# Modulation in two stages: three quarters and one quarter of the columns instead of two halves

## What was changed

The modulation is split at three quarters of the columns. Sixteen loads of 1.5 MB give shift and scale of k tiles 0 to 11: six rows of sums, in two PSUM banks. Groups 0 and 1 then go over six parts each (parts 0 to 5 and 6 to 11). Beside them go eight loads of 1 MB, each with the last quarter of two rows of ada_w, and their four sums. The buffers of these loads become three of 1.5 MB instead of six of 1 MB. The late sums are transposed ahead of the twelfth part instead of after the last part of the first stage. The weight chunks are issued at other places in the order: group 0's first after load 13, its third and both of group 1's after loads 17, 19 and 21. The number of sum matmuls stays at 128, and the bytes stay the same. Parts from 12 on (the last two of each group) follow as before.

```diff
@@ -51,11 +51,12 @@
 FT_MAIN = 32
 NEG = -1.0e30
 ADA_GATE = 4
-ADA_RING = 6
+ADA_RING = 3
+EARLY_K = 12
 H1_TURNED = (13, 14, 15)
 SPREAD_AT = 12
-ADA_AT = (2, 0, 1, 1, 1, 1, 1, 1)
-FIRST_CHUNKS_AT = (15, 17, 19, 21)
+ADA_AT = (0, 1, 1, 0, 1, 1, 1, 1, 0, 1, 1, 0)
+FIRST_CHUNKS = {13: (0, 0), 15: (0, 1), 17: (0, 2), 19: (1, 0), 21: (1, 1)}
 N_ADA = 3 * D // GW
 REPLACED = -3.4e38
 MASKED = -3.0e38
@@ -70,6 +71,8 @@
 
 IQ_W = (GW + IDX_D + IDX_H) // 2
 
+EARLY_SUMS = [(h // 2, 2 * s + h if h < 2 else s, 0) for s in range(2) for h in range(3)]
+LATE_SUMS = [(2, x, x // 2) for x in range(CK)]
 GROUPS_IN = ([(R_F + GW * q, GW) for q in range(2)] + [(R_Q + GW * q, GW) for q in range(2)]
              + [(R_I + GW * q, GW) for q in range(2)] + [(I_Q + GW + IQ_W, IQ_W), (I_Q + GW, IQ_W), (I_Q, GW)]
              + [(A_Q + GW * q, GW) for q in range(8)]
@@ -117,8 +120,8 @@
     chunks = 0
     groups_before = 0
 
-    def __init__(self, sources, k_tiles, groups, columns=None, halved=False):
-        self.halved = halved
+    def __init__(self, sources, k_tiles, groups, columns=None, early=0):
+        self.early = early
         self.sources, self.cpg, self.groups, self.columns = sources, k_tiles // CK, groups, columns
         self.parts = PARTS * self.cpg
         self.c0, self.g0 = Gemm.chunks, Gemm.groups_before
@@ -135,9 +138,10 @@
         return self.columns[j][1] if self.columns else GW
 
     def part(self, j, n=0):
-        if self.halved and j < 2:
-            half, rest = divmod(n, self.parts // 2)
-            return self.n0 + self.parts * half + self.parts // 2 * j + rest
+        if self.early and j < 2:
+            if n < self.early:
+                return self.n0 + self.early * j + n
+            return self.n0 + 2 * self.early + (self.parts - self.early) * j + n - self.early
         return self.n0 + self.parts * j + n
 
     def last(self, j):
@@ -289,7 +293,7 @@
 
         gate_raw = [proj[:, c, A_Q:A_Q + CK * GW].rearrange("p (k n) -> p k n", k=CK) for c in range(2)]
         lb, lb_cols = proj[:, :, I_Q:I_Q + A_W], cols[:, C_LB:C_LB + 2 * A_W // P].rearrange("p (q c) -> p q c", q=2)
-        ada_raw = [proj[:, t, c:c + 2 * A_W] for t, c in ((0, R_Q), (0, R_I), (1, R_Q), (1, R_I), (1, A_Q), (1, A_V))]
+        ada_raw = [proj[:, t, c:c + 3 * A_W] for t, c in ((0, R_Q), (1, R_Q), (1, A_Q))]
         kc = proj[:, :, R_F:R_F + A_W]
         lf = ka = proj[:, :, A_G:A_G + A_W]
         qa = proj[:, :, R_G:R_G + A_W]
@@ -342,7 +346,7 @@
         ps = [ctx.enter_context(nc.psum_tensor(f"ps{i}", [P, TT, GW], F32)) for i in range(2)]
         pm = [ctx.enter_context(nc.psum_tensor(f"pm{i}", [P, GW], F32)) for i in range(4)]
 
-        mod_sums, mod_turns = (ps[1][:, 1], pm[3]), (ps[1][:, 0], pm[3])
+        mod_sums = (ps[1][:, 0], ps[1][:, 1], pm[3])
 
         w1v = a["w_in"].rearrange("a (c k p) n -> (a c) p k n", k=CK, p=P)
         w2v = a["w_in_2"].rearrange("a (c k p) n -> (a c) p k n", k=CK, p=P)
@@ -350,7 +354,7 @@
         def view(name):
             return a[name].rearrange("a (c k p) n -> (a c) p k n", k=CK, p=P)
 
-        g_in = Gemm([(w1v, 0)], KT, len(GROUPS_IN), GROUPS_IN, halved=True)
+        g_in = Gemm([(w1v, 0)], KT, len(GROUPS_IN), GROUPS_IN, early=EARLY_K // HT)
         g_o = Gemm([(view("w_out"), 0)], KT, 4)
         g_i2 = Gemm([(w2v, 0)], KT, len(GROUPS_I2), GROUPS_I2)
         g_b = Gemm([(view("w_br_hyena_2"), 0), (view("w_br_attn_2"), 0)], KT // 2, 8)
@@ -396,7 +400,7 @@
 
         def stream(sp, gm, beside=None):
 
-            for j in range(2 if gm.halved else 0, gm.groups):
+            for j in range(2 if gm.early else 0, gm.groups):
                 for c in range(gm.cpg):
                     load(sp, gm, j, c)
                 if beside is not None:
@@ -590,19 +594,21 @@
                 nc.tensor.transpose(bank(pe, "w1", "v")[:, 0:EMB], w1_rows[:], ident[0:EMB, 0:EMB]).then_inc(filled, 1)
 
             pe.wait_ge(sig("c_silu"), 1)
-            pe.wait_ge(sig("sums_clear"), 2)
+            pe.wait_ge(sig("sums_clear"), 3)
             def sum_rows(i):
-                half, k = divmod(i, KT)
-                pe.wait_ge(ada_landed[i % ADA_RING], 16 * (i // ADA_RING + 1))
-                for q in range(CK):
-                    m = mm(mod_sums[half][CHUNK // 2 * q:CHUNK // 2 * q + 1, :], c_sig[:, k:k + 1],
-                           ada_raw[i % ADA_RING][:, q * GW:q * GW + GW], start=(k == 0), stop=(k == KT - 1), skip_group_check=True)
+                pe.wait_ge(ada_landed[i % ADA_RING], 16 * sum(1 if k < KT else 2 for k in range(i % ADA_RING, i + 1, ADA_RING)))
+                for x, (b, r, k) in enumerate(EARLY_SUMS if i < KT else LATE_SUMS):
+                    k += i if i < KT else 2 * (i - KT)
+                    m = mm(mod_sums[b][CHUNK // 2 * r:CHUNK // 2 * r + 1, :], c_sig[:, k:k + 1],
+                           ada_raw[i % ADA_RING][:, x * GW:x * GW + GW], start=i in (0, KT), stop=i in (KT - 1, KT + KT // 2 - 1),
+                           skip_group_check=True)
                 m.then_inc(ada_used, 1)
 
-            def turn_sums(half):
-                pe.wait_ge(sig("mod_read"), half + 1)
-                for q in range(CK):
-                    m = nc.tensor.transpose(mod_turns[half][:, q * P:q * P + P], mod_rows[:, half, q * P:q * P + P], ident[:])
+            def turn_sums(late):
+                pe.wait_ge(sig("mod_read"), 3 if late else 2)
+                for x, b in enumerate(mod_sums[2:] if late else mod_sums[:2]):
+                    for q in range(CK):
+                        m = nc.tensor.transpose(b[:, q * P:q * P + P], mod_rows[:, x, q * P:q * P + P], ident[:])
                 m.then_inc(sig("mod_turned"), 1)
 
             for i in range(KT):
@@ -811,22 +817,21 @@
                     turn_unit("h1", hbuf, n + 3)
                 drained(("h1", n))
 
-            left = iter(range(KT, 2 * KT))
+            left = iter(range(KT, KT + KT // 2))
             for j in range(2):
-                for n in range(g_in.parts // 2):
+                for n in range(g_in.early):
                     for i in itertools.islice(left, ADA_AT[g_in.part(j, n)]):
                         sum_rows(i)
                     if j == 1 and n == 0:
                         pe.wait_ge(sig("mod_ready"), 1)
                     if j == 0 and n == 0:
                         pe.wait_ge(sig("lb_read"), 1)
+                    if j == 1 and n == g_in.early - 1:
+                        turn_sums(1)
                     multiply_group(pe, g_in, j, halves, turn_h1 if j == 0 else None, None, ns=(n,))
-            for i in left:
-                sum_rows(i)
-            turn_sums(1)
             for j in range(2):
                 multiply_group(pe, g_in, j, halves, turn_h1 if j == 0 else None, beside if j else None,
-                               ns=range(g_in.parts // 2, g_in.parts))
+                               ns=range(g_in.early, g_in.parts))
             for j in range(2, g_in.groups):
                 multiply_group(pe, g_in, j, halves, None, beside)
             multiply(pe, g_o, halves, made("mix"), beside)
@@ -1225,25 +1230,36 @@
             dve.sem_inc(sig("lb_read"), 1)
             def modulation(half):
 
-                dve.wait_ge(ada_used, KT * (half + 1))
-                v.tensor_copy(mod_rows[:, half], mod_sums[half][:, :]).then_inc(sig("mod_read"), 1)
+                dve.wait_ge(ada_used, KT * (half + 2) // 2)
+                for x, b in enumerate(mod_sums[2:] if half else mod_sums[:2]):
+                    v.tensor_copy(mod_rows[:, x], b[:, :]).then_inc(sig("mod_read"), 1)
                 dve.wait_ge(sig("mod_turned"), half + 1)
-                m, c = (x.rearrange("p (s h q j) -> p s h q j", s=2, h=2, q=2)[:, :, half] for x in (mod_cols[:], cols[:, C_AB:C_AB + 2 * KT]))
-                for s_ in range(2):
-                    turned = mod_turns[half][:, :].rearrange("p (j q r) -> p q j r", j=CK, q=CK)[:, 2 * s_:2 * s_ + 2, :, 0]
-                    link(v.tensor_tensor(m[:, s_], turned, c[:, s_], ALU.add))
-                k = slice(KT // 2 * half, KT // 2 * half + KT // 2)
+                m, c = (x.rearrange("p (s h j) -> p s h j", s=2, j=CK) for x in (mod_cols[:], cols[:, C_AB:C_AB + 2 * KT]))
+                turned = [b[:, :].rearrange("p (j q r) -> p q j r", j=CK, q=CK)[:, :, :, 0] for b in mod_sums]
+                if half:
+                    link(v.tensor_tensor(m[:, :, 3], turned[2][:, 0:2], c[:, :, 3], ALU.add))
+                    link(v.tensor_tensor(m[:, :, 3], turned[2][:, 2:4], m[:, :, 3], ALU.add))
+                else:
+                    for s_ in range(2):
+                        v.tensor_tensor(m[:, s_, 0:2], turned[0][:, 2 * s_:2 * s_ + 2], c[:, s_, 0:2], ALU.add).then_inc(v_chain, 1)
+                        links[0] += 1
+                    link(v.tensor_tensor(m[:, :, 2], turned[1][:, 0:2], c[:, :, 2], ALU.add))
+                k = slice(EARLY_K, KT) if half else slice(0, EARLY_K)
```

(52 more changed lines are left out.)

## What the kernel has to compute

```python
mod = jax.nn.silu(c) @ ada_w[layer] + ada_b[layer]          # ada_w: 2048 x 6144
shift, scale, gate = jnp.split(mod, 3, axis=-1)
h = rms_norm(x, norm_g[layer]) * (1.0 + scale[:, None, :]) + shift[:, None, :]
proj = h @ w_in[layer]                                      # the first large product
...
x = x + gate[:, None, :] * mix
```

## The kernel as it stood

| | before |
|---|---|
| measured, median of 3 | 2020.05 us |
| profiled execution, its own time | 2018.48 us |
| its span in the profile | 2016.7 us |
| mean granted TensorE clock | 0.986 of full |
| TensorE (PE) busy | 1968.1 us, 98% |
| VectorE (DVE) busy | 1276.8 us, 63% |
| ScalarE (ACT) busy | 920.2 us, 46% |
| read from HBM | 403.27 MB, 201 GB/s over the span |

### Its profile

How to read it: one execution, slowest core, us unless ns; L and a number is a source line. 1 busy time by engine, 2 the same in 40 slices (tenths; PEclk the granted TensorE clock), 3 DMA queues, 4 the chain that set the end, 5 groups by cost and what they waited for, 6 DMA issues and landing times.

```text
span 2016.7 us, 23595 instructions
## 1 busy us (share of the span) xinstructions
PE 1968.1 (98%) x9257; PEld 1582.0 (78%) x9257; DVE 1276.8 (63%) x1647; ACT 920.2 (46%) x1213; POOL 386.1 (19%) x588
## 2 busy tenths in 40 slices
PE   5889999999999999999999999999999999999999
PEld 0468887878878878777888888888888888888887
DVE  4367789897666679779865665554555454454443
ACT  2256434556544434455554444544444444443332
POOL 0000008999999920000000000000000000000000
PEclk7989999999999999999999999999999999999999
DMA  9986776655656755454446555555556565656554
GB/s 387 401 269 234 234 244 209 190 181 177 207 185 212 234 171 185 149 165 150 155 152 198 190 185 189 186 189 188 188 188 189 190 192 192 198 178 198 188 190 165
DMA packets 197827, 406.89 MB, mean 202 GB/s; under 512 B 8843, under 2 KB 15060, under 8 KB 197076
## 3 DMA queue, kind: packets, MB, share of 16 engines
q1 hardware_dynamic: 183696, 376.40, 56.3%
q10 hardware_dynamic: 12260, 22.50, 3.4%
q0 software_dynamic: 1760, 6.49, 1.7%
HBM read 403.27 MB, written 2.10 MB: 201 GB/s over the span
## 4 chain that ended last, share of the span: by engine, by line
PE 73%; POOL 19%; DMA 3%; DVE 2%; issue 2%; ACTq 0%; ACT 0%; SPq 0%; POOLq 0%; DVEq 0%
PE ps L464 45%; PE ps L471 22%; POOL proj L2430 17%; PE pm L565 4%; DMA proj<-in_ada_w 2%; POOL h3T L2430 1%; PE pm L577 1%; POOL proj L2409 1%; DMA raw<-in_w_in 0%; DVE raw_lo L431 0%; PE pm L973 0%; PE pm L637 0%; DMA proj<-in_z 0%; PE ps L565 0%; ACTq L1958 0%
## 5 line engine op out<-in xcount | busy, mean ns | idle before, releaser
L431 DVE TENSOR_TENSOR raw_lo<-raw,w_hi 128x1024 fp32r<-128x1024 f32 (+1 forms) x648 | 798.0, 1235 | 542.9 <-ACT w_hi L422 533.5
L422 ACT ACTIVATE w_hi<-raw 128x1024 fp32r<-128x1024 f32 (+1 forms) x648 | 680.4, 1051 | 836.7 <-PE ps L471 748.8
L464 PE MATMUL ps<-w_hi,h_hi 128*128 128x512 f32 (+1 forms) x2332 | 929.5, 399 | 0.7 <-ACT kT L2052 0.7
L464 PE MATMUL ps<-w_hi,h_lo 128*128 128x512 f32 (+1 forms) x2332 | 906.9, 389 | 0.0
L471 PE MATMUL ps<-raw_lo,h_hi 128*128 128x512 f32 (+1 forms) x2332 | 619.8, 388 | 6.1 <-DVE raw_lo L431 6.1
L464 PEld LDWEIGHTS ps<-w_hi,h_hi 128*128 128x128 f32 x2332 | 441.1, 189 | 100.6 <-issue 10.2
L471 PEld LDWEIGHTS ps<-raw_lo,h_hi 128*128 128x128 f32 x2332 | 435.8, 188 | 98.4 <-DVE raw_lo L431 8.7
L464 PEld LDWEIGHTS ps<-w_hi,h_lo 128*128 128x128 f32 x2332 | 441.3, 189 | 89.9 <-issue 4.6
L2430 POOL TENSOR_TENSOR proj<-proj 128x128 f32<-128x128 f32 x264 | 181.4, 692 | 12.9
L2430 POOL TENSOR_TENSOR proj<-proj,w1T 128x128 f32<-128x128 f32 x165 | 107.1, 657 | 11.6 <-DMA proj<-in_z 4.4
L464 PE MATMUL ps<-w_hi,hid_hi 128*128 128x512 f32 x256 | 100.0, 391 | 0.0
(11 more groups left out here) (342 smaller groups left out, 1119.1 us busy)
## 6 DMA issues: line engine op xcount, KB each, us to landing
raw<-in_w_in SPq DMA_DIRECT2D x136, 1024.0 KB, 5.3
raw<-in_w_ffn_gate SPq DMA_DIRECT2D x44, 1024.0 KB, 5.2
raw<-in_w_ffn_up SPq DMA_DIRECT2D x44, 1024.0 KB, 5.2
raw<-in_w_ffn_down SPq DMA_DIRECT2D x44, 1024.0 KB, 5.1
proj<-in_ada_w SPq DMA_DIRECT2D x32, 1024.0 KB, 14.0
raw<-in_w_out SPq DMA_DIRECT2D x32, 1024.0 KB, 5.1
proj<-in_ada_w ACTq DMA_DIRECT2D x16, 1024.0 KB, 6.8
raw<-in_w_br_hyena SPq DMA_DIRECT2D x8, 1024.0 KB, 5.0
```

The costliest lines, as they stand in the source:

```text
L422: nc.scalar.activation(w_hi[:, p % HRING, :, 0:gm.width(j)], raw[:, k % RING, e:e + HT, 0:gm.width(j)], ACT.Copy).then_inc(hi_done, 1)
L431: nc.vector.tensor_tensor(raw_lo[:, k % RING, e:e + HT, 0:gm.width(j)], raw[:, k % RING, e:e + HT, 0:gm.width(j)], w_hi[:, p % HRING, :, 0 ...
L464: nc.tensor.matmul(ps[pair][:, t, 0:gm.width(j)], l[:, tok], hi[:, i, 0:gm.width(j)], start=(k == 0 and l is x_hi), stop=False)
```

## Measured

The edit hardly moved the run time (+0.35%).

The changed kernel takes 2027.14 us (median of 5 runs, 2025.37 to 2029.13) against 2019.42 us (median of 5, 2019.15 to 2020.16): a ratio of 1.0035, 95% interval 1.0025 to 1.0046. The profiled execution took 2025.37 us, its span is 2023.6 us, 6.9 us more than before. Traffic is the same (403.27 MB read from HBM), and TensorE's busy time grew by only 2.0 us, from 1968.1 to 1970.1: most of the 6.9 us is time in which TensorE waited.

What follows compares the result with a forecast made beforehand. Transfers were taken to bound the kernel until about 96 us, then TensorE. Start near 84 us, 45.9 us of work and a 1 to 2 us gap put part 12 near 131.5, about 6.5 us later: 2026.5 us, range 2021.5 to 2032.

Steps and rivals of the forecast that it cites:

- Bytes set the start: Early loads: 24 MB instead of 16 plus a 1 MB weight chunk; sixteenth load lands 9 x 2.57 = 23 us later.
- the modulation's chain: Last early sums to first h tile: 6.2 us before, about 1.5 us longer, about 1 us back from earlier weight halves.
- the 24: First product: TensorE's start was put 24 us later than in the kernel before.
- the 84: First product: TensorE was to start near 84 us, after sums ending near 77.
- the prediction's other way: Early loads: longer rows beat 408 GB/s, chain hidden, start near 78 us, 2019 us; faster by over 0.2% had chance 0.08.
- TensorE's work from the start to part 12: First product to part 12: parts, sums, transposed units and low clock, 32.6 + 9.5 + 2.2 + 1.6 = 45.9 us.
- a gap of 1 to 2 us: Ahead of the twelfth part: the late modulation, turned there, should leave TensorE this gap.
- The first part at the lower clock: First part after TensorE's start: some 1.6 us for running at the lower clock.
- From there on nothing changes: From part 12 on: hardly a wait, so what is gained or lost by then reaches the end unchanged.
- a loss of 6.5 us: At part 12: begins near 131.5 us against 125.14, about 6.5 us net lost.

## Looking back

### Why the prediction was right, and where it missed

**The main cause.** The kernel became 7.7 us slower (2019.4 to 2027.1 us) because the first product of the w_in projection waits for the modulation of twelve k tiles instead of eight. 8 MB of modulation matrix and a 1 MB weight chunk more are loaded ahead of the last of these sums, at 408 to 411 GB/s, nearly the rate of before (402 to 408). The first product begins at 82.6 us instead of 62.4, 20.2 us later. Closing the hole between the two modulations gave back 15.7 us, and 2.4 us more were lost behind that: 6.9 us between the profiled spans. With each of the sixteen early loads cut from 1.5 to 1 MB and TensorE's work unchanged (k tiles 8 to 11 then got the wrong shift and scale), in the six 1 MB buffers of the kernel before, the first product began at 63.3 us and the kernel took 2006.0 us. So these 8 MB are worth about 20 us of the time.

**Bytes set the start: right.** The prediction counted nine megabytes at 2.57 us, 23 us later for the sixteenth load; its sums ended 22.4 us later (75.3 against 52.9). With one weight chunk issued behind the last early load instead of ahead, the start came 2.35 us earlier, about the price of one megabyte. The start was forecast near 84 us and was 82.6. The last sums ended 1.7 us sooner than taken (77), and the modulation's chain, sums to first h tile, measured 6.0 us against 6.7 forecast; against that stand 1.2 us from the h tile to the first product, mostly its transposes, which the forecast of the start left out. The prediction also called the start 24 us later. It was 20.2, mostly because the kernel before had the sums of two late loads (1.9 us) ahead of its first product; the forecast time doesn't rest on the 24, as it was added up from the 84.

The Trainium skill, "DMA: Bandwidth & Descriptors", section "Bandwidth", gives 425 GB/s for a single 16 MB transfer issued from GpSimd and 435 as the ceiling of the ports; the 411 GB/s here, on loads issued by SyncE, sits a little below, and leaves little to be gained by longer rows. The rows grew from 4 KB to 6 KB, and the windows between 20 and 80 us went from 402 and 408 GB/s to 408 and 411. So the prediction's other way, a start near 78 us by faster rows, did not come.

**TensorE's work from the start to part 12: right.** Part 12 is the first part that both kernels do alike, behind everything that the change moved. Forecast were 45.9 us of work up to it and a gap of 1 to 2 us; measured, 47.05 us in all, with a visible gap of 0.9. The first part at the lower clock was counted with 1.6 us over the usual 2.72. In the kernel before, the one it was read from had cost 2.0 (4.70 us), and it measured 1.8 (4.49 us). With a third of the early sums left out the start moved by 0.3 us only, so the second round of sums is free while TensorE waits for loads.

**"From there on nothing changes": wrong.** This is the step that failed. The forecast stood at part 12 with a loss of 6.5 us and carried that to the end. At part 12 the loss was 4.5 us, and 6.9 us at the end of the span: 0.3 came in part 12 itself, which took 3.05 us behind its wait instead of 2.72, 1.6 between 165 and 175 us, and about half a microsecond later. The middle one is TensorE's clock. Windows of the kernel before, then of the kernel after (stretch and its length, then busy us of TensorE's matmuls and weight loads, VectorE, ScalarE and GpSimd; clock, DMA share and GB/s are the last three columns):

```profile
160.00:164.00 4.00, 4.00 (x36) 3.92 (x35) 3.36 (x4) 1.46 (x2) 0.00 (x0) 1.00 0.61 233
164.00:168.00 4.00, 4.00 (x11) 3.13 (x11) 2.32 (x3) 1.25 (x2) 0.00 (x0) 0.57 0.67 229
168.00:172.00 4.00, 4.00 (x19) 3.27 (x18) 3.14 (x5) 2.03 (x3) 0.00 (x0) 1.00 0.70 231
```

```profile
167.00:169.00 2.00, 2.00 (x17) 2.00 (x16) 1.21 (x2) 0.00 (x0) 0.00 (x0) 0.78 0.10 38
169.00:173.00 4.00, 4.00 (x11) 3.23 (x12) 1.98 (x3) 1.25 (x2) 0.00 (x0) 0.50 0.63 190
173.00:177.00 4.00, 4.00 (x15) 3.15 (x15) 2.53 (x4) 1.66 (x3) 0.00 (x0) 0.75 0.47 135
```

Both kernels drop to the lower level (1.2 GHz) around the end of a block of 32 small matmuls, which takes 3.5 to 4.0 us on the chain. Each has a stationary operand of 128x128 and only two moving columns. This is their line in the kernel after (shortest, median and longest ns, first and last start, form):

```profile
L569 PE MATMUL pm<-ind,proj x32: 165/251/353, 165.2 to 169.0; 128*128 128x2 f32 x32
```

Before, the clock fell at about 164.1 us, just behind the block, and was low for about 3.4 us (0.57 of the 4 us window at 164 is a share of 0.86 at half speed). After, it fell within the block, about a microsecond before its end, and was low for 0.9, 4.0 and 2.0 us in the three windows, 6.9 in all (6.8 by windows of half a microsecond). At half speed a microsecond there loses half of one: 1.7 and 3.4 us lost, 1.7 apart, and the parts measured 1.6. By the Trainium skill, "TensorE: Matmul & The Clock Gate", section "Terms", the penalty is the throttled time times one minus the clock's ratio; the trace agrees, 1.7 by that rule against 1.6. With the first weight chunk issued behind the last early load, the same stretch came 2 us earlier, and the clock was low for 3.4 us only (the same windows):

```profile
166.00:170.00 4.00, 4.00 (x14) 3.36 (x15) 1.51 (x3) 1.25 (x2) 0.00 (x0) 0.57 0.49 148
170.00:174.00 4.00, 4.00 (x19) 3.24 (x18) 3.35 (x6) 2.03 (x3) 0.00 (x0) 1.00 0.76 258
```

So the same work is done with 3.4 or with nearly 7 us of low clock. All seven traces show one or the other: 3.4 us also with three buffers in the kernel before and with the shorter early loads in three buffers, and about 6.8 with four sums instead of six and with the shorter loads in six buffers. What decides between the two was not found: no run changed it alone. Where the last half microsecond came from wasn't settled; TensorE's waits for VectorE between 300 and 450 us grew from 2.2 to 2.6 us, which would be most of it.

The sum came out close partly by luck. Forecast was a loss of 6.5 us; measured were 6.9 us between the profiled spans and 7.7 between the medians. Two errors met: 2 us too much up to part 12, and 2.4 us behind it that the forecast didn't have.

### What to carry to other kernels

When a product waits for a prologue that saturates the transfers, count the bytes ahead of its first matmul before anything else: each megabyte cost 2.35 to 2.5 us here, while a hole later can be closed for at most what it holds (18 us here), and only by work that is already there. Issue the weight chunks behind the last load that the first product waits for: with the first chunk moved there and nothing else changed, the first product began 2.35 us earlier and the kernel took 2022.7 us against 2027.1. Before cutting a ring of buffers, compare the bytes it keeps under way: 4.5 MB in three buffers kept the rate, 3 MB in three didn't.

### What the runs showed of the hardware that was not expected

- A stream of 1 MB loads was slower with fewer buffers: 401 to 408 GB/s with six, 372 to 373 with three in the kernel before, and 332 in one stretch of 20 us (then 401) with three in the changed kernel; three buffers of 1.5 MB gave 408 to 411. A buffer is also held while TensorE sums it, 1.04 us for four sums and 1.88 for six at the full clock. In the stretch at 332 GB/s one load's sums took 3.6 us at the lower clock, and the rate fell to 164 GB/s for 4 us. No run separates this hold from the bytes under way. The cut from six to three cost 13 us in the kernel before (2019.4 to 2032.6). By the Trainium skill, "DMA: Bandwidth & Descriptors", section "Anatomy of one DMA — SWDGE (gpsimd) path", about 2 us of a transfer are fixed and mostly completion; these loads are issued by SyncE, and no run here splits their time that way, but a fixed share that needs other loads beside it would show as it did here. The DMA share did not tell these rates apart well: it was 0.99 to 1.00 at 372 to 373 GB/s and 1.01 to 1.04 at 401 to 411.
- Six one-column fp32 sums over four quarters of the array took 1.88 us at the full clock, four took 1.04, and of sixteen such differences 0.3 us reached the start of the first product, while TensorE waited for loads.
- In the last 2 us of 32 matmuls with a stationary operand of 128x128 and two moving columns each, or just behind them, TensorE's clock fell to 1.2 GHz in all seven traces, though the matmuls followed each other without a wait; it stayed low for 3.4 us in four of them and for about 6.8 in three.
